# Modulation products of a diffusion trunk: which operand stays in TensorE

## The diff under test

The conditioning becomes the stationary operand (128x2) and a slice's 256 columns stream past it, eight matmuls of 256 columns per slice. Slices go in pairs; the first of a pair writes output partitions 0 and 1 (column quarter 0), the second partitions 32 and 33 (column quarter 1), and their matmuls alternate. Each part of a slice's reads is released at its eighth matmul, so both slots of a pair come free together. The result is already two rows, so the ScalarE copy and the transposes go; VectorE adds the bias after every pair and applies one plus scale and gain where it is a scale slice. The slots' next loads wait for the reads of `w_mod` and no longer for the transpose. Bias and gain are loaded broadcast to two partitions, and the scratch areas have moved.

```diff
...
@@ -432,9 +431,9 @@
 
         def load_weight(sp, key, src, col, extra=None):
             slot, _, before = weights[key]
-            if key[0] == "wmod" and before is not None and before[0][0] == "wmod":
-
-                sp.wait_ge(S("wmod_read", key[1]), before[0][2] + 1)
+            if before is not None and before[0][0] == "wmod":
+
+                sp.wait_ge(S("wmod_read", before[0][1]), before[0][2] + 1)
             elif before is not None:
                 box, use = boxes[before[1]]
                 sp.wait_ge(box_ready[box], use + 1)
@@ -527,20 +526,22 @@
 
             return t_seg[:, :] if seg in (0, 5) else CAT[:, 0:D]
 
-        cond_raw = AR[0:16, 0:P]
+        cond_raw = AR[0:16, 16:16 + P]
 
         def cond_t(l):
-            return u_ring[:, 1, 0:16] if l == 0 else AR[:, 128:144]
+            return mod_area(l)[:, 0:16]
+
+        def mod_area(l):
+            return u_ring[:, :, :].rearrange("p n d -> p (n d)") if l == 0 else AR
 
         def mod_at(l, part, what):
 
-
-            base = u_ring[:, 2 * part, :] if l == 0 else AR[:, 256 + 640 * part:896 + 640 * part]
-            rows = 2 * 2 * (MOD_SLICES[part][1] - MOD_SLICES[part][0])
-            at = {"sb": 0, "row": 128, "bias": 256, "gain": 384, "mask": 512}[what]
-            if what == "sb":
-                return base[:, at:at + rows]
-            return base[0:rows, at:at + (1 if what == "mask" else P)]
+            n = WC * (MOD_SLICES[part][1] - MOD_SLICES[part][0]) // 2
+            at = 16 + 2560 * part + {"row": 0, "bias": n, "gain": 2 * n}[what]
+            return mod_area(l)[:, at:at + (2 * WC if what == "gain" else n)]
+
+        def is_scale(s):
+            return s // 4 in (1, 4)
 
         block = ctx.enter_context(nc.Block())
 
@@ -557,30 +558,32 @@
                 sp.dma_start(cond_raw[0:8, :], T["c_ctx"].rearrange("(k p) -> k p", p=P)).then_inc(S("cond_in", l), 16)
                 sp.dma_start(cond_raw[8:16, :], T["c"][0].rearrange("(k p) -> k p", p=P)).then_inc(S("cond_in", l), 16)
 
-            def mod_rows_in(l):
-
-                sp.wait_ge(S("gain_one", l), 2)
-                for part, (lo, hi) in enumerate(MOD_SLICES):
-                    n = 2 * (hi - lo)
-                    for g in range(2):
-                        sp.dma_start(mod_at(l, part, "bias")[n * g:n * g + n, :],
-                                     T["b_mod"][l].rearrange("(k p) -> k p", p=P)[2 * lo:2 * hi]).then_inc(S("mod_in", l), 16)
-                        row = n * g + (8 if part == 0 else 16)
-                        sp.dma_start(mod_at(l, part, "gain")[row:row + 8, :],
-                                     T["norm_ffn_g" if part else "norm_mix_g"][l].rearrange("(k p) -> k p", p=P)).then_inc(S("mod_in", l), 16)
-                    sp.dma_start(mod_at(l, part, "mask"), T[f"scale_rows{part}"]).then_inc(S("mod_in", l), 16)
-
-            def mod(l, part):
+            def mod_rows_in(l, parts):
+
+                for part in parts:
+                    lo, hi = MOD_SLICES[part]
+                    bias = T["b_mod"][l, lo * WC:hi * WC].rearrange("(k j n) -> j k n", j=2, n=WC)
+                    gain = T["norm_ffn_g" if part else "norm_mix_g"][l].rearrange("(k j n) -> j k n", j=2, n=WC)
+                    for j in range(2):
+                        sp.dma_start(mod_at(l, part, "bias")[32 * j:32 * j + 2, :].rearrange("g (k n) -> g k n", n=WC),
+                                     bias[j].partition_broadcast(2)).then_inc(S("mod_in", l, part), 16)
+                        sp.dma_start(mod_at(l, part, "gain")[32 * j:32 * j + 2, :].rearrange("g (k n) -> g k n", n=WC),
+                                     gain[j].partition_broadcast(2)).then_inc(S("mod_in", l, part), 16)
+
+            def mod(l, part, beside=lambda: None):
                 for s in range(*MOD_SLICES[part]):
                     load_weight(sp, ("wmod", l, s), T["w_mod"][l], s * WC)
+                    if s == NW - 1:
+                        beside()
 
             def mod_out(l, part):
-                lo, hi = (m // 4 for m in MOD_SLICES[part])
-                n = 8 * (hi - lo)
-                sp.wait_ge(S("mod_row", l), part + 1)
-                for g in range(2):
-                    sp.dma_start(modrow[l, g, lo:hi].rearrange("m (k p) -> (m k) p", p=P),
-                                 mod_at(l, part, "row")[n * g:n * g + n, :]).then_inc(S("mod_out", l), 16)
+                lo, hi = MOD_SLICES[part]
+                sp.wait_ge(S("mod_taken", l), hi // 2)
+                sp.wait_ge(S("mod_row", l), 2 * (part + 1))
+                for j in range(2):
+                    sp.dma_start(modrow[l, :, lo // 4:hi // 4].rearrange("g m (k j n) -> j g (m k) n", j=2, n=WC)[j],
+                                 mod_at(l, part, "row")[32 * j:32 * j + 2, :].rearrange("g (k n) -> g k n", n=WC)
+                                 ).then_inc(S("mod_out", l), 16)
                 sp.wait_ge(S("mod_out", l), 32 * (part + 1))
 
             def load_bc(l, g, m, slot, name):
@@ -704,8 +707,7 @@
                 load_seg(seg, l, g)
 
             mod_in(0)
-            mod(0, 0)
-            mod_rows_in(0)
+            mod(0, 0, lambda: mod_rows_in(0, (0, 1)))
             x_in(0, CTX)
             mod_out(0, 0)
             bc_in(0, CTX)
@@ -727,10 +729,9 @@
             prep_end(0, SMP)
             load_h(2)
             mod_in(1)
+            mod_rows_in(1, (0, 1))
             for part in range(2):
                 mod(1, part)
-                if part == 0:
-                    mod_rows_in(1)
             for part in range(2):
                 mod_out(1, part)
             with Segments(sp, 2, 4, per_seg) as seg:
@@ -851,26 +852,23 @@
                 filled(nc.tensor.transpose(box[:, 0:16], cond_raw, ident[0:16, 0:16]), ("condT", l))
                 given(pe, ("condT", l))
 
-            def mod_slices(l, part, box, lo, hi):
+            def mod_slices(l, box, lo, hi):
 
                 ct = cond_t(l).rearrange("p (g c) -> p c g", g=2)
-                first, end = MOD_SLICES[part]
-                for s in range(lo, hi):
-                    w = weight(pe, ("wmod", l, s))
-                    for j in range(2):
-                        at = 2 * (2 * (s - first) + j)
-                        for c in range(DC):
-                            last = nc.tensor.matmul(box[:, at:at + 2], w[:, c, j * P:(j + 1) * P],
-                                                    ct[:, c, :], start=(c == 0), stop=(c == DC - 1))
-                    last.then_inc(S("wmod_read", l), 1)
+                for s in range(lo, hi, 2):
+                    pair = s // 2
+                    if pair >= 2:
+                        pe.wait_ge(S("mod_taken", l), pair - 1)
+                    at = 512 * (pair % 2)
+                    ws = [weight(pe, ("wmod", l, s + j)) for j in range(2)]
+                    for c in range(DC):
+                        for j in range(2):
+                            ins = nc.tensor.matmul(box[32 * j:32 * j + 2, at:at + WC], ct[:, c, :], ws[j][:, c, :],
+                                                   start=(c == 0), stop=(c == DC - 1))
+                            if c == DC - 1:
+                                ins.then_inc(S("wmod_read", l), 1)
                     if l:
-                        rows(MOD_RATE)
-
-            def mod_turn(l, part):
-                n = 4 * (MOD_SLICES[part][1] - MOD_SLICES[part][0])
-                pe.wait_ge(S("mod_sb", l), part + 1)
-                box = fill(pe, ("modT", l, part))
-                filled(nc.tensor.transpose(box[0:n, 0:P], mod_at(l, part, "sb"), ident[:, :]), ("modT", l, part))
+                        rows(2 * MOD_RATE)
 
             def cw_turn(l, g):
                 rows = CW_ROWS if l == 0 else 3
@@ -1084,18 +1082,13 @@
                         filled(last, ("sc", l, g, n))
 
             cond(0)
-            mod_slices(0, 0, ps_v, *MOD_SLICES[0])
-
-            nc.tensor.matmul(ps_v[:, 512:514], ident[:, :], ident[:, 0:2], start=True, stop=True).then_inc(S("mod_sums", 0), 1)
-            mod_turn(0, 0)
+            mod_slices(0, ps_v, *MOD_SLICES[0])
             cw_turn(0, CTX)
             turn_h(0, CTX, "hT", "h_tok")
             even_a(CTX)
             even_qkv(CTX)
             lo, hi = MOD_SLICES[1]
-            attend(CTX, 0, lambda h: mod_slices(0, 1, ps_v, lo + 2 * h, lo + 2 * h + 2))
-            nc.tensor.matmul(ps_v[:, 512:514], ident[:, :], ident[:, 0:2], start=True, stop=True).then_inc(S("mod_sums", 0), 1)
-            mod_turn(0, 1)
+            attend(CTX, 0, lambda h: mod_slices(0, ps_v, lo + 2 * h, lo + 2 * h + 2))
             conv_norm(CTX)
             mix_out(0, CTX)
             turn_h(0, CTX, "h2T", "h2_tok")
@@ -1124,10 +1117,11 @@
                 rows(TOPK * (s - 2) - place[1])
             cond(1)
             for part in range(2):
-                box = fill(pe, ("mod", 1, part))
-                mod_slices(1, part, box, *MOD_SLICES[part])
```

(76 more changed lines are left out.)

## The program it belongs to

```python
def modulation(l, cond):
    m = jax.nn.silu(cond) @ w_mod[l] + b_mod[l]
    return m.reshape(cond.shape[0], 1, N_MOD, D_MODEL)

def modulate(x, g, shift, scale):
    return rms_norm(x, g) * (1 + scale) + shift

for l in range(DEPTH):
    mc = modulation(l, c_ctx[None, :])
    ms = modulation(l, c)
    hc = modulate(xc, norm_mix_g[l], mc[:, :, 0], mc[:, :, 1])
    hs = modulate(xs, norm_mix_g[l], ms[:, :, 0], ms[:, :, 1])
    ...                                   # mixer of layer l gives oc, o_s
    xc = xc + mc[:, :, 2] * oc
    xs = xs + ms[:, :, 2] * o_s
    hc = modulate(xc, norm_ffn_g[l], mc[:, :, 3], mc[:, :, 4])
    hs = modulate(xs, norm_ffn_g[l], ms[:, :, 3], ms[:, :, 4])
    xc = xc + mc[:, :, 5] * peer(hc, ...)
    xs = xs + ms[:, :, 5] * peer(hs, ...)
```

## Where the time went without the edit

| what | value |
|---|---|
| time, median of 3 runs | 4840.79 us |
| span of the profiled execution | 4857.0 us |
| TensorE busy | 3388.1 us (70%) |
| VectorE busy | 2968.8 us (61%) |
| GpSimd busy | 2922.1 us (60%) |
| modulation matmuls, layer 0 (8.7 to 249.5 us) | 164.0 us busy, 768 records of 128x2 |
| modulation matmuls, layer 1 (1331.2 to about 1562 us) | 147.0 us busy, 768 records of 128x2 |
| whole stretch 1331 to 1408 us | PE busy 68.11, granted clock 0.50, 389 GB/s |
| whole stretch 0 to 120 us | PE busy 89.49, granted clock 0.96, 151 GB/s |
| whole stretch 120 to 240 us | PE busy 111.61, granted clock 0.52, 142 GB/s |

### Profiler output for the unedited kernel

The page is one execution under the profiler, slowest core; times in us unless marked ns, Lnnn a source line. Parts: engine busy times, 40 slices in busy tenths (PEclk is TensorE's granted clock), DMA queues, the critical chain, the costliest instruction groups (busy, mean ns, idle before and its releaser), DMA issues.

```text
span 4857.0 us, 35744 instructions
## 1 busy us (share of the span) xinstructions
PE 3388.1 (70%) x9610; PEld 1792.8 (37%) x9610; DVE 2968.8 (61%) x6689; ACT 874.0 (18%) x1890; POOL 2922.1 (60%) x2564
## 2 busy tenths in 40 slices
PE   7956577765699676676677767956645776667667
PEld 7953444532276222232443223622212222222222
DVE  0342776777854666666355666677886665665663
ACT  0011122121101222122122211021111222211211
POOL 0022522556864777777457754556777777777776
PEclk9578788887757888888899978977768888889899
DMA  4475744689998999999899997788999999999998
GB/s 151 139 251 208 264 141 132 221 334 343 366 346 314 383 374 383 397 384 368 295 347 360 373 376 262 262 334 320 365 357 376 356 384 372 366 367 365 373 365 321
DMA packets 550226, 1553.48 MB, mean 320 GB/s; under 512 B 51294, under 2 KB 210494, under 8 KB 549896
## 3 DMA queue, kind: packets, MB, share of 16 engines
q0 software_dynamic: 368640, 1342.34, 74.1%
q1 hardware_dynamic: 158344, 187.92, 11.4%
q10 hardware_dynamic: 23040, 20.98, 1.3%
HBM read 1524.61 MB, written 26.44 MB: 319 GB/s over the span
## 4 chain that ended last, share of the span: by engine, by line
PE 43%; DMA 17%; DVE 15%; POOL 11%; issue 10%; ACT 3%; SPq 1%; ACTq 0%; DVEq 0%; POOLq 0%
PE ps_v L839 22%; PE ps_box L899 7%; DMA v_ring<-in_peer_v_dram,idx 6%; POOL u_ring L774 5%; POOL v_ring L785 5%; DMA u_ring<-in_peer_u_dram,idx 5%; PE ps_v L863 3%; PE ps_box L1055 3%; PE ps_box L863 2%; DMA w_slots<-in_w_mod_dram 2%; DVE onehot L1584 1%; ACT diag L1196 1%; DMA sc<-AR 1%; DVE si L1586 1%; DVE u_ring L1556 1%
## 5 line engine op out<-in xcount | busy, mean ns | idle before, releaser
L839 PE MATMUL ps_v<-v_ring,diag 128*128 128x512 f32 x3976 | 2100.6, 674 | 1149.8 <-ACT diag L1196 791.2
L774 POOL DMA_INDIRECT u_ring<-in_peer_u_dram,idx x1280 | 1470.4, 1149 | 1234.8 <-DVE act_v L1556 523.7
L1556 DVE CUSTOM_DVE_ANT_0 u_ring<-u_ring,h_cur 128x1024 f32<-128x1024 f32 x1280 | 1542.1, 1224 | 887.9 <-DMA u_ring<-in_peer_u_dram,idx 868.6
L785 POOL DMA_INDIRECT v_ring<-in_peer_v_dram,idx x1280 | 1451.5, 1134 | 677.4 <-PE ps_v L839 369.4
L839 PEld LDWEIGHTS ps_v<-v_ring,diag 128*128 128x128 f32 x3976 | 794.4, 212 | 2345.1 <-issue 1395.0
L1196 ACT ACTIVATE diag<-ident,w_v 128x128 f32<-128x128 f32 x994 | 379.0, 398 | 1655.0 <-PE ps_v L839 1390.7
L899 PE MATMUL ps_box<-HT,w_slots 128*128 128x128 f32 (+1 forms) x1792 | 525.6, 453 | 32.5 <-DMA w_slots<-in_w_in_odd_dram 20.4
L899 PEld LDWEIGHTS ps_box<-HT,w_slots 128*128 128x128 f32 x1792 | 295.9, 207 | 260.8 <-issue 249.1
L1570 DVE SCALAR_TENSOR_TENSOR t_seg<-v_ring,w_v,t_seg 128x1024 f32<-128x1024 f32 x152 | 195.9, 1289 | 6.5 <-issue 6.0
L1570 DVE SCALAR_TENSOR_TENSOR CAT<-v_ring,w_v,CAT 128x1024 f32<-128x1024 f32 x130 | 167.2, 1286 | 36.1 <-issue 34.2
L863 PEld LDWEIGHTS ps_v<-u_ring,w_slots 128*128 128x128 f32 x768 | 165.3, 334 | 3.9 <-issue 3.9
(11 more groups left out here) (174 smaller groups left out, 2004.5 us busy)
## 6 DMA issues: line engine op xcount, KB each, us to landing
w_slots<-in_w_mod_dram SPq DMA_DIRECT2D x48, 1024.0 KB, 7.6
w_slots<-in_peer_wq_dram SPq DMA_DIRECT2D x32, 1024.0 KB, 13.2
u_ring<-in_peer_u_dram,idx POOLq DMA_INDIRECT x1280, 6.5
v_ring<-in_peer_v_dram,idx POOLq DMA_INDIRECT x1280, 6.5
w_slots<-in_w_in_odd_dram SPq DMA_DIRECT2D x16, 1024.0 KB, 16.6
w_slots<-in_w_in_even_dram SPq DMA_DIRECT2D x14, 1024.0 KB, 8.0
BC<-modrow SPq DMA_DIRECT2D x20, 512.0 KB, 8.4
sc<-AR ACTq DMA_DIRECT2D x80, 128.0 KB, 6.8
```

The costliest lines, as they stand in the source:

```text
L774: pool.indirect_dma_start(out=u_ring[:, k % NU, :], out_offset=None, in_=u_rows, in_offset=bass.IndirectOffsetOnAxis(ap=idx[:, h % 4, k:k ...
L785: pool.indirect_dma_start(out=v_ring[:, k % NV, :], out_offset=None, in_=v_rows, in_offset=bass.IndirectOffsetOnAxis(ap=idx[:, h % 4, k:k ...
L839: last = nc.tensor.matmul(ps_v[:, 512 * half:512 * half + 512], diag[:, r % NDIAG, :], v_ring[:, r % NV, 512 * half:512 * half + 512], sta ...
L1556: nc.vector.tensor_tensor_reduce(u_ring[:, k % NU, :], u_ring[:, k % NU, :], h_cur[:, :], 1.0, 0.0, ALU.mult, ALU.add, act_v[:, h % 2, k:k ...
```

## Forecast, written ahead of the run

The prediction took TensorE to bound the kernel where the change acts, with almost nothing overlapping it. Savings of 22 (first part) + 35 (attention) + 3 (transposes, load) + 10 (layer 1) = 70 us gave 4771 us, range 4725 to 4835.

## Measured

New time over old: 0.9897, so faster.

The kernel takes 4796.81 us after the change, the median of 13 runs (4769.77 to 4818.22), against 4841.49 us before (13 runs, 4813.58 to 4873.97). The ratio is 0.9897, with a 95% interval of 0.9875 to 0.992: about 50 us faster (39 to 61; the medians lie 45 us apart). The profiled span of after is 4772.8 us; as its partner of before was 4857.0 us, above its median, the two traces are 84 us apart. The early stretches repeat closely: the prompt's output matmuls begin at 263.26 us in the trace of before and at 263.77 us in that of a kernel with the same layer 0.

A forecast was written before the change was run, and what follows sets the result against it.

The forecast's parts named there:

- They are bound by swapping 128x128 weights: Layer 0's old modulation matmuls: 214 ns per record at either clock, set by weight swaps and not by the two streamed columns.
- The quarters overlap: Pairs of slices after the change: if column quarters overlap, about 3.5 us at full clock and 7 at half.
- Every pair waits for a slice, 5.3 us: Three slots hold one pair and a half, so each pair waits for a slice requested when the previous pair ended.
- The first part saves 22 us: Layer 0's first eight slices: start 3 us later, then 4 x 3.5 + 3 x 5.3 = 30 us for 54.7.
- What follows the first part stays as it was: Behind layer 0's first eight slices: the prediction lists no added cost there.
- The attention saves 35 us: Layer 0, prompt's attention: per head 13.4 + 1.7 becomes 5.3 + 3.5 to 7, near 10.5 us.
- Transposes and the earlier load of the output matrix give 3 us: Layer 0: the transposes and the earlier w_out load together give 3 us.
- Layer 1 saves 10 us: Layer 1: two slices and four rows move 6.3 MB, 16 to 20 us per pair against 19, over 12 pairs.
- four rows of 3.62 us: Layer 1: work that a pair of slices was said to share the chip with.
- The way to a slower kernel, 14 us per pair at half clock without overlap: Both layers: a head takes 19 us (32 more), layer 1 100 more, less 12 elsewhere: 4960 us; slower 0.12.

## Afterwards

### Why the prediction was right in direction, for a reason only half right

The main cause is TensorE's clock in layer 0, and the overlap of two slices decides how much of it is kept. The old matmuls, 128x128 weights with two columns streamed past, left TensorE at half clock for all of the modulation there, 13.44 us per pair of slices; the same matmuls with those two columns streamed 64 times over, every weight load kept, took 7.15 us per pair, and that kernel alone took 4770.2 us against 4841.9 before. The change streams 256 columns per matmul, which brings the clock up within each pair: with the two slices' matmuls put one slice after the other a pair took 8.0 to 8.8 us. Letting them overlap in two column quarters brings it to 5.0 to 6.6 us. Against that stands a new wait of 5.3 us per pair, in which the clock falls again. It eats nearly all that the clock alone gives: without the overlap the kernel took 4827.4 us, ratio 0.9985 (0.9962 to 1.0008). With the new form in layer 0 alone the kernel took 4795.8 us against 4841.6, 41 of the 50 us; in layer 1 alone 4829.3, 11 us.

The 4796.8 us lie in the predicted range of 4725 to 4835, and the direction was right. The forecast of 4771 us was 26 us below: it expected 70 us of gain (22 in the first part, 35 in the attention, 3 from transposes and an earlier load, 10 in layer 1), and 50 were measured (39 to 61; 45 between the medians). Ahead of the prompt's output matmuls 60 us were expected and 41.5 measured. The wrong reason given for the old cost (below) did little harm to the larger part of the sum, as that took the old 13.44 us per pair as measured and set a range of both clocks against them; that the total stayed in the range does not bear the reason out.

- **"They are bound by swapping 128x128 weights", whatever the clock: half of the reason failed.** The prediction saw 214 ns per record at a granted clock of 1.00 and 210 at 0.50 and took the cost for one that the clock does not touch. But the reading of 1.00 was of the program's first 60 us, and the single records last 353 ns there, as they do at 0.50 in the attention; at a true full clock, in layer 1, they last 251 ns and a slice takes 3.47 us and not 6.7 to 6.8. Both stretches were at half clock. That the two columns are not what a record waits for was right: at full clock a record comes every 108 ns with 2 columns and every 112 ns with 128, both with a weight load each. So at full clock the old form is little slower than the new one without overlap, 6.94 us per pair (twice 3.47) against 6.14.
- **The quarters overlap: right.** Where a pair follows other work without a gap it takes 3.58 us, against 6.14 us in turn, 1.7 times for two quarters. The Trainium skill, page "TensorE: Matmul & The Clock Gate", section "Part 3: Packing small matmuls — row/col tiling", says that matmuls in different column tiles run at the same time, and gives 2.38 times for three tiles; the traces here agree for two. Given the release in pairs, the overlap is what is left of the gain: with the two slices' matmuls merely put in turn the kernel took 4827.4 us, not clear of the kernel before.
- **Every pair waits for a slice, 5.3 us: right.** The waits of layer 0 measured 5.1 to 5.5 us. Both slots of a pair come free together, and with three slots the next pair lacks its second slice just then.
- **The first part saves 22 us: the step that failed.** The step took four pairs at 3.5 us, full clock, on the same reading of 1.00. They took 6.43, 5.62, 5.29 and 5.17 us, 8.5 us more together: behind each wait of 5.4 us the pair begins at a clock of 0.50 (1.2 GHz). The prediction had made the clock a question of the attention alone, and had not asked what its own new waits do to it. The same Trainium skill page, section "Why this matters for your kernels", warns of idle gaps between bursts of matmuls because the clock falls in them; the trace agrees, with 0.50 read in the first half of the pair behind each of the five gaps looked at.
- **What follows the first part stays as it was: missed.** The prediction put nothing down for it. The store of the modulation rows took 9.91 in place of 3.18 us. Ten small broadcast loads are issued before it, the last of them 9 us ahead of the store before the change (56 and 65 us) and 5 us ahead after it (47 and 52), and their packets were still in the queue. With the same loads issued ahead of the slices the store took 1.41 us. So the first part saved 13.1 us and 6.7 of them went into this wait.
- **The attention saves 35 us: right in size.** It saved 35.1 us. The term allowed for both clocks (3.5 to 7 us per pair), and the pairs measured 5.0 to 6.6.
- **Transposes and the earlier load of the output matrix give 3 us: missed.** From the last modulation product to the output matmuls the kernel takes 15.9 us in place of 13.8. The load is no longer waited for, but VectorE is: its convolution taps, hidden beside the longer attention before, end later than the attention now. 2.2 us were gained ahead of the attention, so the two cancel.
- **Layer 1 saves 10 us: right in size.** With the new form in layer 1 alone the kernel took 4829.3 us against 4841.6, ratio 0.9978, about 11 us (2 to 19). The stretch is held by transfers: 368 GB/s, where the columns form left it at 337. One line was misread on the way: a pair does not share TensorE with "four rows of 3.62 us". The 3.62 us are 4 records, one row at half clock; the other of the two rows behind a slice was added up by VectorE there. The 10 us were worked out from bytes and do not rest on it.
- **The way to a slower kernel, 14 us per pair at half clock without overlap: not met, and not even without overlap.** With the slices in turn a pair took 8.0 to 8.8 us, since with 256-column streams the clock rises within each (0.50 over the first 2.4 us of a pair, 1.00 over the last 3.5).

The step that the prediction did not draw to its end: if each pair waits for a slice because both slots are freed together, freeing each alone may be worth more than the overlap that it gives up. With the slices in turn and each slot released after its own eight matmuls the kernel took 4765.8 us, 31 us less than the change. With the same order of matmuls and both slots freed together it took 4827.4 us, so it is waiting and freeing slice by slice that gives this, 62 us, and not the order.

### What to carry to other kernels

A busy TensorE is not always a fast one: where it runs matmuls of two streamed columns, compare the length of single records with the same shape elsewhere, and stream more columns, by swapping the operands or even by repeating them. The repeated columns, one edit in the old kernel, gave 66 us (46 to 85) where the whole change gave 50 (39 to 61). Before two slices are paired for the sake of overlap, count the buffers: with three of them, a pair that frees its buffers together turned the load's latency into a wait here, and TensorE paid for that wait again at a lower clock. A fourth buffer was not tried. And when a stage gets shorter, look at what was issued in its shadow, as small loads and another engine's work that it used to hide come into view behind it.

### What was not expected of the hardware

- The old matmuls kept TensorE busy for all of the 118.80 us of the attention and were granted a clock of 0.50 throughout. With 128 columns streamed past the same weights it came up after the first pair (9.18 us, then 7.15 each), and with 256 columns in turn, busy for 58.81 of 59.20 us, it stood at 0.96. Yet in layer 1 the thin matmuls did run at full clock from 1515 to 1547 us (records of 251 ns), between dense matmuls of 512 columns that take as long as they do.
- The clock's reading did not hold in this program's first stretch. The first pair after the change reads 1.00, but half of its records last 631 ns or more, as they do where 0.50 is read, against 379 ns at a true 1.00; the old first part reads 1.00 with records of 353 ns, those of 0.50. In an idle stretch it told as little: 29.3 to 34.5 us reads 1.00, and the pair that follows begins at 0.50.
- A float32 record of 256 columns with two stationary columns takes 192 ns in turn (6.14 us for 32), where the prediction had estimated 214.
